# Gate sigmoids of a merge built from Exp and Ln passes, spread over the steps of the attention

## The edit

For the merges 0, 1 and 2 the sigmoid becomes three passes on ScalarE over the two gates of one column block: `Exp(-g)`, `Ln(1 + .)`, `Exp(-.)`. A pass is taken from a queue, one a step, behind ln; what is still in the queue when A of that column block begins is emitted first. A column block's branches now follow the gates of the next one, there is no `gap` in these merges, and the copy of the gates is bounded below at -40. Merge 3, behind the attention, stays as it was, with one sigmoid for two column blocks. The filler's portion of a step is worked out as before, from the units and the slots left.

```diff
--- before.py
+++ after.py
@@ -357,10 +357,35 @@
             out += [("g", "q", c, n) for n in range(1, 4)]
             return out
 
-        def merge(c):
+        def merge_in_turn(c):
+
             out = []
             if c in (1, 2):
                 out += [("i", "hload", c + 1)]
+
+            def gates(dm):
+                return ([("g", "G", c, dm), ("g", "H", c, dm)] + [("i", "wst", dm)] * (c == 0)
+                        + [("i", "sg", c, dm)])
+
+            def branches(dm):
+                n = 8 * c + dm + 3
+                return ([("g", "A", c, dm), ("g", "B", c, dm), ("i", "madd", c, dm)]
+                        + [("i", "wm", n // 8, n % 8)] * (n < 32))
+
+            out += gates(0)
+            for dm in range(1, 8):
+                out += gates(dm) + branches(dm - 1)
+            out += [("i", "xm", c, 0), ("i", "xm", c, 1)] + branches(7)
+            for tl in range(4):
+                out += [("g", "O", c, tl, 0), ("g", "O", c, tl, 1)]
+                if tl < 2:
+                    out += [("i", "xm", c, tl + 2)]
+            return out
+
+        def merge(c):
+            if c < 3:
+                return merge_in_turn(c)
+            out = []
             for b in range(4):
                 pair = (2 * b, 2 * b + 1)
                 for dm in pair:
@@ -388,10 +413,19 @@
         fill = []
         part = [0]
 
+        passes = []
+
+        def passes_until(item):
+            while item in passes:
+                emit(*passes.pop(0))
+
         def give(units, gaps):
             while fill:
                 e = fill[0]
-                if e[0] == "i":
+                if e[0] == "i" and e[1] == "sg":
+                    passes.extend(("sg", e[2], e[3], j) for j in range(3))
+                    fill.pop(0)
+                elif e[0] == "i":
                     emit(*e[1:])
                     fill.pop(0)
                 elif e[0] == "gap":
@@ -403,6 +437,8 @@
                 else:
                     key = e[1:]
                     if part[0] == 0:
+                        if key[0] == "A":
+                            passes_until(("sg", key[1], key[2], 2))
                         open_group(key)
                     d = DEPTH[key[0]]
                     n = min(units, d - part[0])
@@ -495,6 +531,8 @@
                 emit("z", s + 2)
             if s + 1 < NS:
                 emit("ln", s + 1)
+            if passes:
+                emit(*passes.pop(0))
             if is_meta(s):
                 if part[0]:
                     give(DEPTH[fill[0][1]] - part[0], False)
@@ -623,6 +661,8 @@
                 count("norm", it)
             elif it[0] in ("kcast", "vcast", "madd", "sig", "xm", "hload"):
                 count(it[0], it[1:])
+            elif it[0] == "sg":
+                count("sg", it[1:])
             elif it[0] == "K":
                 count("K", it[1:])
             elif it[0] == "vg":
@@ -677,7 +717,7 @@
         wmb_out = [sem("wmb_out%d" % i) for i in range(3)]
         wo_land, wao_land, wd_land, gfin_land = sem("wo_land"), sem("wao_land"), sem("wd_land"), sem("gfin_land")
         hload_land, yload_land = [sem("hload_land%d" % i) for i in range(2)], [sem("yload_land%d" % i) for i in range(2)]
-        sig_made, m_made = sem("sig_made"), sem("m_made")
+        sig_made, sg_made, m_made = sem("sig_made"), sem("sg_made"), sem("m_made")
         x1_land, x1_out = [sem("x1_land0"), sem("x1_land1")], [sem("x1_out0"), sem("x1_out1")]
         gsig_made, ms_step, ms_made, xs_out = sem("gsig_made"), sem("ms_step"), sem("ms_made"), sem("xs_out")
         wgu_land = [sem("wgu_land0"), sem("wgu_land1")]
@@ -1124,6 +1164,20 @@
                 elif kd == "soft" and it[2] == 4:
                     act.wait_ge(w2_step, 3 * it[1] + 3)
                     act.activation(s2_t, w2_t, AF.Exp).then_inc(ew_made, 1)
+                elif kd == "sg":
+                    c, dm, j = it[1:]
+                    g = gate[:, 2 * (dm % 2):2 * (dm % 2) + 2, :]
+                    if j == 0:
+                        act.wait_ge(*drained("H", c, dm))
+                    else:
+                        act.wait_ge(sg_made, number["sg", (c, dm, j - 1)])
+
+                    if j == 0:
+                        act.activation(g, g, AF.Exp, scale=-1.0).then_inc(sg_made, 1)
+                    elif j == 1:
+                        act.activation(g, g, AF.Ln, bias=1.0).then_inc(sg_made, 1)
+                    else:
+                        act.activation(g, g, AF.Exp, scale=-1.0).then_inc(sg_made, 1)
                 elif kd == "sig":
                     act.wait_ge(*drained("H", it[1], 2 * it[2] + 1))
                     act.activation(gate, gate, AF.Sigmoid).then_inc(sig_made, 1)
@@ -1356,10 +1410,18 @@
                     n = 8 * c + dm
                     if n >= 2 and kd == "G":
                         dve.wait_ge(m_made, number["madd", ((n - 2) // 8, (n - 2) % 8)])
-                    dve.tensor_copy(gate[:, 2 * (dm % 2) + (kd == "H"), :], out).then_inc(up, 1)
+                    g = gate[:, 2 * (dm % 2) + (kd == "H"), :]
+                    if c < 3:
+
+                        dve.tensor_scalar(g, out, -40.0, None, ALU.max).then_inc(up, 1)
+                    else:
+                        dve.tensor_copy(g, out).then_inc(up, 1)
                 elif kd in ("A", "B"):
                     c, dm = key[1:]
-                    dve.wait_ge(sig_made, number["sig", (c, dm // 2)])
+                    if c < 3:
+                        dve.wait_ge(sg_made, number["sg", (c, dm, 2)])
+                    else:
+                        dve.wait_ge(sig_made, number["sig", (c, dm // 2)])
                     g = gate[:, 2 * (dm % 2) + (kd == "B"), :]
                     dve.tensor_tensor(g, out, g, ALU.mult).then_inc(up, 1)
                 elif kd == "O":
```

## What the kernel has to compute

```python
def stick_breaking(q, k, v, bias, q_pos, k_lo):
    z = einsum('bqhd,bkhd->bhqk', q, k) * (HEAD_DIM ** -0.5) + bias
    log_beta = log_sigmoid(z)
    log_1m = where(mask, log_sigmoid(-z), 0.0)
    suffix = cumsum(log_1m, axis=3, reverse=True) - log_1m
    w = where(mask, exp(log_beta + suffix), 0.0)
    return einsum('bhqk,bkhd->bqhd', w, v)

def gated_merge(o_att, y_conv, g_att, g_conv, w_att_out, w_conv_out, w_o):
    y_a = einsum('bte,ed->btd', o_att, w_att_out)
    y_b = einsum('bte,ed->btd', y_conv, w_conv_out)
    m = sigmoid(g_att) * y_a + sigmoid(g_conv) * y_b
    return einsum('btd,de->bte', m, w_o)
# then: residual, RMSNorm, SwiGLU, residual, final RMSNorm; the samples attend
# to 8192 cached tokens each, gathered by a page table
```

## The kernel as it stood

| | |
|---|---|
| time, median of 3 | 1642.42 us (1633.87 to 1642.72) |
| profiled execution | time 1637.51 us, span 1636.0 us, core 6 |
| busy share | PE 82%, DVE 43%, ACT 44%, POOL 40% |
| chain that ended last | PE 50%, DMA 20%, issue 11%, POOL 9%, ACT 6%, DVE 4% |
| ACT, sigmoids of the merges (L1129), whole run | 16 passes of 1909 ns and 15 table loads of 1283 ns, 432.4 to 1053.9 us |
| ACT between 560 and 1110 us, a full step's exp1 (L1040) and factor (L1079, 512 columns) | mean 1113 and 589 ns |
| granted TensorE clock, mean of the core | 0.912 |

### Profiler output for the unedited kernel

One profiled execution on the slowest core, in us unless ns is written; L12 is line 12 of the kernel. 1 busy time (PEld: TensorE's weight loads), 2 busy tenths in 40 slices (PEclk: granted clock), 3 DMA queues, 4 the chain that ended last, 5 costly groups with the idle time before them and its releaser, 6 DMA issues.

```text
span 1636.0 us, 22222 instructions; the slowest of 8 cores (1619.6 to 1636.0 us)
## 1 busy us (share of the span) xinstructions
PE 1342.8 (82%) x6852; PEld 528.9 (32%) x6852; DVE 709.0 (43%) x1185; ACT 727.9 (44%) x932; POOL 647.8 (40%) x516
## 2 busy tenths in 40 slices
PE   3989878977477767889787757987766999999998
PEld 2434322322122222223222223433222344444443
DVE  5765465663354545555443365422112254211132
ACT  3411657866387775878665553201001232111111
POOL 1001789984626877777654311223334000000000
PEclk9999999988689897989788988999778899999999
DMA  9622445558647574457799838469999532434121
GB/s 212 135 80 95 158 142 178 166 165 161 166 108 218 188 234 142 149 193 236 160 169 187 169 80 217 98 128 192 168 166 167 119 129 104 99 69 78 27 103 66
DMA packets 71463, 238.06 MB, mean 146 GB/s; under 512 B 8934, under 2 KB 9190, under 8 KB 66998
## 3 DMA queue, kind: packets, MB, share of 16 engines
q0 software_dynamic: 45648, 145.41, 42.9%
q1 hardware_dynamic: 25702, 91.24, 15.9%
HBM read 280.15 MB, written 34.74 MB: 192 GB/s over the span
## 4 chain that ended last, share of the span: by engine, by line
PE 50%; DMA 20%; issue 11%; POOL 9%; ACT 6%; DVE 4%; SPq 1%; DVEq 0%; ACTq 0%; POOLq 0%
PE ps L908 17%; PE ps L913 10%; DMA arena<-cache_v,arena 8%; DMA arena<-cache_k,arena 8%; POOL arena L1504 6%; PE ps L886 5%; PE ps L861 4%; PE ps L963 2%; POOL arena L1449 2%; DMA arena<-x1s 2%; PE ps L847 2%; PE ps L889 1%; ACT arena L1052 1%; PE ps L946 1%; PE ps L853 1%
## 5 line engine op out<-in xcount | busy, mean ns | idle before, releaser
L1504 POOL TENSOR_TENSOR arena<-arena 128x1024 f32<-128x1024 f32 x128 | 302.2, 2361 | 75.5 <-DMA arena<-cache_k,arena 72.0
L908 PE MATMUL ps<-arena 128*128 128x512 bf16 (+1 forms) x1760 | 329.5, 345 | 0.0
L886 PE MATMUL ps<-arena 128*128 128x512 bf16 x768 | 209.1, 420 | 43.4 <-DVE arena L1359 25.6
L1040 ACT ACTIVATE arena<-ps,arena 128x1024 f32<-128x1024 f32 (+1 forms) x160 | 164.4, 1028 | 137.5 <-PE ps L946 70.0
L1198 DVE TENSOR_REDUCE arena<-arena 128x16 f32<-128x1024 f32 x128 | 155.8, 1218 | 155.7 <-POOL arena L1504 155.7
L1152 ACT ACTIVATE arena<-ps 128x512 f32<-128x512 f32 (+1 forms) x110 | 56.4, 513 | 346.8 <-PE ps L908 346.7
L908 PEld LDWEIGHTS ps<-arena 128*128 128x128 bf16 x1760 | 148.6, 99 | 177.9 <-issue 22.2
L1067 ACT ACTIVATE arena<-ps,arena 128x1024 bf16<-128x1024 f32 (+1 forms) x160 | 164.5, 1028 | 65.7 <-PE ps L964 64.5
L1449 POOL DMA_INDIRECT arena<-cache_v,arena x128 | 122.2, 955 | 158.3 <-PE ps L873 121.3
L1392 DVE TENSOR_TENSOR arena<-ps,arena 128x512 bf16<-128x512 f32 (+1 forms) x110 | 62.4, 583 | 253.6 <-PE ps L908 247.7
L913 PE MATMUL ps<-arena 128*128 128x512 bf16 (+1 forms) x748 | 163.2, 379 | 0.0
(11 more groups left out here) (138 smaller groups left out, 1411.4 us busy)
## 6 DMA issues: line engine op xcount, KB each, us to landing
arena<-w_gu POOLq DMA_DIRECT2D x22, 1024.0 KB, 8.6
arena<-wmb SPq DMA_DIRECT2D x24, 768.0 KB, 5.8
arena<-x SPq DMA_DIRECT2D x32, 512.0 KB, 8.0
arena<-x1s SPq DMA_DIRECT2D x32, 512.0 KB, 5.9
x1s<-arena SPq DMA_DIRECT2D x16, 512.0 KB, 4.0
y<-arena SPq DMA_DIRECT2D x16, 512.0 KB, 2.9
arena<-w_m POOLq DMA_DIRECT2D x8, 768.0 KB, 9.6
wmb<-arena SPq DMA_DIRECT2D x8, 768.0 KB, 13.6
```

What stands on the lines that cost most here:

```text
L886: return pe.matmul(out, w[:, off + n, :], rhs[:, n, :], start=st, stop=sp_)
L908: return pe.matmul(out[:, 0:nn], w[:, 0 if kd == "fg" else 1, n, (f % 2) * 128:(f % 2) * 128 + 128], h2[:, n, c0:c0 + nn], start=st, stop=sp_)
L1040: act.activation(e_t[s % 2][:, :, cols(s):512], pz(s)[:, :, cols(s):512], AF.Exp, bias=sbb[:, h:h + 1]).then_inc(e_made, 1)
L1504: pool.tensor_tensor(k3, k3, qb_t.unsqueeze(1).broadcast_to([128, TK, 512]), ALU.mult).then_inc(k_multiplied, 1)
```

## A guess before measuring

No engine was taken as full in the attention's third and fourth quarter; one step's chain set the pace. Gains of 15, 5 and 0 to 5 us made about 20 us: 1623 us, range 1598 to 1647.

## Measured

Run time went down by 1.1%.

The kernel with the change took 1626.88 us (median of 4 runs) against 1642.57 us; the ratio is 0.9886, with a 95% interval of 0.9839 to 0.9933. (In some executions one die shows a lower clock, among them one of the four with the change, 1657.22 us; the ratios leave these out, and the experiment with all three passes ahead of ln is told by its two others.) The profiled execution took 1628.5 us. Its slowest core, core 0, came into the attention some 15 us later than core 6, with a granted clock of 0.87 against 0.96 ahead of it, where the change does nothing. So the profile after is read on core 6 (span 1617.8 us), the core of the profile before (1636.0 us), or as the median of the eight cores.

A forecast was written before the change was run, and what follows sets the result against it.

The forecast's parts named there:

- the largest term: Second merge's block: 0.6 us gained a step over some 25 steps, 15 us.
- What a sigmoid cost before: On the step chain: 6.5 us each, 4.5 us of loads and pass plus a wait for the gates' copies.
- The place behind the logarithm: The 72 added passes, 76 us of ScalarE, stand behind the logarithm, beside the next prefix-sum matmuls.
- The price of a step with a pass: ScalarE's work in a step: 4.6 us with a pass, about 4.8 us with gaps between instructions; 0.7 us growth.
- The other two merges: First block: 5 us gained, key gathers often ending the wait; third, with transfers at 0.99 share: 0 to 5 us.
- The way to lose: Every block's first pass waits for VectorE's copies, 2 us for 24 blocks; 1665 us; slower by over 1%: 0.15.

## Looking back

### Why the prediction was right, and which of its steps failed

The forecast was 1623 us, and the kernel took 1626.88 us against 1642.57 us, a ratio of 0.9886 (0.9839 to 0.9933), so whether it gained more than 1% is not settled. The gain lies where the largest term had it, in the second of the three merges, but not for the reason given, and the total came out close by luck. The attention runs in steps, numbered by the exponential that makes the weights; the second merge's gates and branches stand in the 22 steps 98 to 120.

**The main cause.** Before, ScalarE did a pair of column blocks' sigmoids in one piece: a table load of 1.28 us, a pass of 1.91 us and a load back of 1.28 us. At each of the four sigmoids of the second merge TensorE then stood for 3.65 to 4.11 us, ran at half clock behind it, and handed the next scores over late. The change cuts this work into passes of 1.07 us, one a step, and a pass fits into the time that ScalarE had left in a step (it was busy for 2.96 of 4.00 us in an undisturbed one). The 22 steps went from 123.9 to 101.3 us, with ScalarE as busy as before (85.25 and 85.95 us); 2.8 us of this lie in the first two of them, ahead of the second merge's first pass. That the size of the piece is what counts is shown by two pairs of runs. With the passes ahead of the logarithm, the 22 steps took 133.2 us with all three in one step and 106.1 us with one a step. With the passes behind the logarithm they took 122.2 us with all three in one step (the whole kernel 1.0106 times the time before) and 101.3 us with one a step, which is the change. The form without table loads is what allows small pieces: every Sigmoid brings its two loads, so the piece for one column block is 3.6 us, and a Sigmoid for each column block behind the logarithm took 127.7 us.

**What a sigmoid cost before.** The prediction had 6.5 us for each, and that holds at three of the four in the second merge: the step with a sigmoid took 8.44 us and the one behind it 6.2 to 6.4 us, against two of 4.1 us; behind the fourth it was 4.6 us. What failed is its account of the part beyond the 4.5 us of loads and pass, which it put down to a wait for VectorE's copies of the gates. In the second merge the load begins at once behind the exponential (692.55 us, after 691.42 + 1.12). The rest is TensorE's late return: matmuls at 1.2 GHz after 3.65 to 4.11 us of idle time, and then ScalarE's own wait of 2.49 to 3.56 us for scores.

**The place behind the logarithm.** The prediction let the passes be cheap because they stand beside the prefix-sum matmuls, off the chain of a step. This step failed. Moving the single passes ahead of the logarithm, onto that chain, cost only 4.8 us in the 22 steps (106.1 against 101.3 us), and for the whole kernel the two intervals, 0.9877 to 0.9912 and 0.9839 to 0.9933, overlap. With larger pieces the place counts for more, about 11 us (133.2 against 122.2 us for three passes together), but by itself it gives little: three together behind the logarithm took about as long as the kernel before (122.2 and 123.9 us).

**The price of a step with a pass.** Foretold were 4.8 us; the 20 steps 100 to 119 took 83.6 us, 4.18 us each, against 5.15 us before. The prediction added full durations and gaps; but back to back, ScalarE's instructions of 1.11 us start 1.00 us apart. So the second merge gave 22.6 us and not 15.

**The other two merges.** For the first the prediction took 5 us of gain, held down by gathers of keys; the 49 steps around it took 248.8 us before and 246.9 us after, 1.9 us less. This step failed too, by a loss for which the sum had no term. The 27 steps of its gates and passes took 155.5 us before and 147.1 us after, so 8.4 us were gained; the seven steps behind them, where its output begins, took 23.4 us on every core before and 32.0 us after, and the gain was gone. There TensorE waits for GpSimd's sum of the last column block's two branches, which stands in GpSimd's order behind a multiply of keys and the issue of a gather: for 4.5 to 7.1 us on the eight cores, against 1.8 us at most before. On core 6, before and after:

```profile
558.68 1.46 PE L889 MATMUL ps<-arena 128*128 128x512 bf16 x6 [1.32 <-POOL arena L1534]
```

```profile
558.89 1.87 PE L929 MATMUL ps<-arena 128*128 128x512 bf16 x4 [6.14 <-POOL arena L1596]
```

With the second merge alone in the new form, and the first in the old, these seven steps took 23.4 us on every core again. So the loss comes with the new form of the first merge. The old order ends a step's filler (`gap`) ahead of the output and the new one does not; that this is the reason is read from the code, and no run put the `gap` back. The gathers themselves stayed as they were: GpSimd's multiplies waited for gathered keys as long as before. On core 6, 357.60 to 606.70 us before and 357.80 to 605.20 us after (who waited for whom, us in total, times, longest):

```profile
POOL arena L1504 <- DMA arena<-cache_k,arena: 52.0, 11, 31.2
```

```profile
POOL arena L1566 <- DMA arena<-cache_k,arena: 52.3, 16, 31.3
```

In the third merge, with transfers at 0.98 to 0.99, 0 to 5 us of gain were foretold, and the steps 120 to 163 took 3.0 us more. Its gates and passes (130 to 152) took 131.5 us against 132.7 us; the time was lost where the outputs begin, behind the second merge (120 to 122: 11.1 against 8.4 us) and behind the third (152 to 163: 63.9 against 61.3 us). What these steps waited for was not isolated. From step 4 to 163 the attention took 19.7 us less, where about 20 were foretold: that is luck, as a term that was too low and losses behind the merges that were not foreseen made up for each other.

**The way to lose.** The prediction named a wait of every block's first pass for VectorE's copies. It is there, for ScalarE on core 6 between 400 and 960 us, before and after:

```profile
ACT L1129 <- DVE arena L1359: 29.8, 4, 20.5
```

```profile
ACT arena L1176 <- DVE arena L1416: 42.6, 7, 25.3
```

But it grew by 12.8 us only, and 0.4 us of it lie in the 22 steps of the second merge. The longest, 25.3 us, stands behind the gather stall of 31 us, as that of 20.5 us did before; 7.1 us, against 1.9 us before, are the first pass of the third merge.

**What stays open.** With the second merge alone in the new form the kernel took 0.9936 times the time before (0.9912 to 0.9960), 107.9 us in the 22 steps. How its neighbours in the old form cost the missing 6.6 us there was not isolated: 2.4 us of it lie in the first of these steps, ahead of the first pass; in one step on core 6 a first pass waits 1.65 us for the gates' copies and two passes fall together, in another two passes fall together.

### What to carry to other kernels

Where two engines hand work to each other every step, the price of an extra piece of work is set by its size against the time left in one step, not by its sum: over 22 steps, three passes at once cost 27.1 us more than the same passes one a step, both ahead of the logarithm (133.2 and 106.1 us). Before moving such work about, ask whether it can be cut, and whether another form (here exp and ln from the table already loaded) allows smaller pieces. An average busy share of 69% (85.25 of 123.60 us) hid that ScalarE set the pace once in five steps. And look at what comes right behind the stretch that was made faster: here the first merge gained 8.4 us in its passes and lost 8.6 us right behind them, most of it in its output's wait for the last sum.

### What the runs showed of the hardware that was not expected

Back to back, ScalarE's passes overlap: before the change, the exponential that makes the weights starts at 687.26 us and lasts 1.11 us, and the logarithm starts at 688.26 us. The Trainium skill, "ScalarE: Activation LUTs", section "What ACT_TABLE_LOAD costs", says that successive ones overlap by about 93 ns; the trace agrees, with 0.11 us here. The same section counts about 2.66 us for a switch of tables, 1.28 us of it the load and the rest a drain. The load of 1.283 us is as in the trace, but it begins 0.01 us behind the exponential ahead of it (691.42 + 1.12, then 692.55 us), and the pass behind it starts 1.30 us after the load began (693.85 us), so no further drain is seen; the measurement decides.

TensorE's clock made the sigmoids of the second merge dearer: after 3.67 us without a matmul it was granted 0.50 (1.2 GHz) for the next 2.7 us, and at all four sigmoids of this merge two prefix-sum matmuls took 1.01 us in place of 0.60 us.
